# A decoder layer on eight cores: VectorE sums the next tile's squares, the leader's x is loaded first, and a norm's exponential is kept next to its logarithm

**Trace summary.** One profiled execution on the slowest core, in us unless ns is written; L12 is line 12 of the kernel. 1 busy time (PEld: TensorE's weight loads), 2 busy tenths in 40 slices (PEclk: granted clock), 3 DMA queues, 4 the chain that ended last, 5 costly groups with the idle time before them and its releaser, 6 DMA issues.

```text
span 1644.0 us, 27962 instructions; the slowest of 8 cores (1631.0 to 1644.0 us)
## 1 busy us (share of the span) xinstructions
PE 1537.0 (93%) x9454; PEld 1492.4 (91%) x9454; DVE 715.9 (44%) x1421; ACT 736.5 (45%) x1437; POOL 268.5 (16%) x512
## 2 busy tenths in 40 slices
PE   6999999899998999999989999799998998999996
PEld 5999889889997999989989999799998997889995
DVE  3331464543324643155554422573315754433136
ACT  3112665642147611275574124841138474511266
POOL 3211210112121221111112112022111110111110
PEclk9999999999998999998999999899999995999998
DMA  9865843468666796565446668399556443566661
GB/s 282 255 186 160 233 142 102 112 181 250 186 193 191 208 328 209 170 184 167 102 156 208 200 176 249 112 279 319 177 160 202 137 142 100 158 177 175 203 190 69
DMA packets 83452, 305.39 MB, mean 186 GB/s; under 512 B 9538, under 2 KB 12498, under 8 KB 82548
## 3 DMA queue, kind: packets, MB, share of 16 engines
q0 software_dynamic: 73040, 283.97, 58.4%
q1 hardware_dynamic: 10276, 19.65, 3.7%
HBM read 292.83 MB, written 10.75 MB: 185 GB/s over the span
## 4 chain that ended last, share of the span: by engine, by line
PE 79%; DMA 7%; ACT 6%; DVE 4%; issue 4%; DVEq 0%; SPq 0%; ACTq 0%; POOLq 0%; POOL 0%
PE ps_bank L472 78%; DMA sb_wring<-f2a 3%; DMA sb_wring<-f2b 2%; ACT L519 2%; DMA sb_wring<-f1b 1%; ACT sb_xnB L519 1%; DVE sb_hB L522 1%; DVE sb_xnB L522 1%; DMA sb_ngl<-ngl 1%; ACT sb_ta L519 1%; PE ps_bank L496 1%; ACT sb_WA L519 1%; PE ps_bank L504 0%; ACT sb_sqB L519 0%; DVE sb_WA L527 0%
## 5 line engine op out<-in xcount | busy, mean ns | idle before, releaser
L472 PE MATMUL ps_bank<-sb_xnA,sb_wring 128*128 128x344 f32 x2208 | 410.6, 332 | 19.0 <-DVE sb_WA L527 8.6
L472 PE MATMUL ps_bank<-sb_xnB,sb_wring 128*128 128x344 f32 x2208 | 396.6, 323 | 6.6 <-ACT sb_xnB L519 5.7
L472 PEld LDWEIGHTS ps_bank<-sb_xnA,sb_wring 128*128 128x128 f32 x2208 | 370.1, 197 | 27.2 <-issue 26.0
L472 PEld LDWEIGHTS ps_bank<-sb_xnB,sb_wring 128*128 128x128 f32 x2208 | 358.2, 190 | 13.5 <-issue 13.1
L472 PE MATMUL ps_bank<-sb_WA,sb_wring 128*128 128x344 f32 x1872 | 330.7, 323 | 11.4 <-DVE sb_WA L527 4.7
L472 PE MATMUL ps_bank<-sb_WB,sb_wring 128*128 128x344 f32 (+1 forms) x1904 | 333.7, 320 | 1.7 <-DVE sb_wring L522 1.0
L472 PEld LDWEIGHTS ps_bank<-sb_WA,sb_wring 128*128 128x128 f32 x1872 | 301.6, 189 | 17.8 <-issue 17.5
L472 PEld LDWEIGHTS ps_bank<-sb_WB,sb_wring 128*128 128x128 f32 x1904 | 309.1, 190 | 2.6 <-issue 2.4
L607 POOL DMA_DIRECT2D sb_wring<-f2a x132 | 69.7, 528 | 367.1 <-PE ps_bank L472 334.9
L519 ACT ACT_TABLE_LOAD x91 | 116.8, 1283 | 27.4 <-DMA sb_ngl<-ngl 14.4
L607 POOL DMA_DIRECT2D sb_wring<-f1a x132 | 69.7, 535 | 290.7 <-PE ps_bank L472 280.7
(11 more groups left out here) (198 smaller groups left out, 1647.6 us busy)
## 6 DMA issues: line engine op xcount, KB each, us to landing
sb_wring<-f1a POOLq DMA_DIRECT2D x132, 512.0 KB, 10.0
sb_wring<-f2a POOLq DMA_DIRECT2D x132, 512.0 KB, 5.5
sb_wring<-f1b POOLq DMA_DIRECT2D x48, 704.0 KB, 5.5
sb_wring<-f2b POOLq DMA_DIRECT2D x48, 704.0 KB, 5.3
sb_wring<-wca POOLq DMA_DIRECT2D x24, 512.0 KB, 6.8
sb_wring<-wo POOLq DMA_DIRECT2D x24, 512.0 KB, 5.6
sb_wring<-wpg POOLq DMA_DIRECT2D x24, 512.0 KB, 7.3
sb_wring<-wg POOLq DMA_DIRECT2D x12, 512.0 KB, 6.7
```

What stands on the lines that cost most here:

```text
L472: ins = e.matmul(out.ap, a.ap, b.ap, start=(first and i == 0), stop=(last and i == n_ - 1))
```

**Timings so far.**

| | before |
|---|---|
| time, median of 3 runs | 1643.7 us (1640.93 to 1648.77) |
| profiled execution: its time, span of the slowest core | 1645.65 us, 1644.0 us |
| spans of the cores | 1631.0 to 1644.0 us, mean granted TensorE clock 0.967 to 0.975 |
| TensorE matmul busy | 1537.0 us, 93% |
| VectorE busy | 715.9 us, 44% |
| ScalarE busy | 736.5 us, 45%; 91 activation table loads, 116.8 us |
| DMA | 305.39 MB, mean 186 GB/s |
| chain that ended last | PE 79%, DMA 7%, ACT 6%, DVE 4%, issue 4% |

**Computes.**

```python
def rms_norm(x, g):
    return x * rsqrt(mean(x * x, axis=-1) + EPS) * g

def swiglu(x, w_gate, w_up, w_down):
    return (silu(x @ w_gate) * (x @ w_up)) @ w_down

def decoder_layer(x, p, s0, conv0, ng, ...):
    h = x + 0.5 * rms_norm(swiglu(rms_norm(x, ng[0]), f1_gate, f1_up, f1_down), ng[1])
    mix, s_new, conv_new = token_mixer(rms_norm(h, ng[2]), s0, conv0, ...)
    h = h + rms_norm(mix, ng[3])
    h = h + 0.5 * rms_norm(swiglu(rms_norm(h, ng[4]), f2_gate, f2_up, f2_down), ng[5])
    gate = sigmoid(rms_norm(h, ng[6]) @ w_ple_gate)
    return h + rms_norm((p @ w_ple_proj) * gate, ng[7]), s_new, conv_new
```

**Modification.** The diff does four things. (1) In the ple stage the squares of the next x are no longer summed block by block by eight matmuls in a held bank: the first two squares stay in a buffer of two blocks, each later pair is added to it by one VectorE addition of 688 columns, and two matmuls at the end of the stage sum the two blocks, in a bank that is asked for only then. (2) The pending loads of the norm gains and of stream A's first x are put out before anything else, and the scheduler's model gives a wide load on SyncE a share of the memory link, where it gave it a flat 3 us. (3) Every exponential with scale -0.5 gets 20 us of priority in the scheduler's key. (4) An operation can have two ways, on two engines; no operation of this kernel is given a second one, and those lines are left out below, as are those that put a helper in place of the same instruction.

```diff
+PAIR = 20.0
...
+            elif writes and ndma == 1 and width > 400:
+                self.link = max(self.link, start + 2.0) + 0.0018 * width
+                self.done[tok] = self.link + 0.5
             else:
                 self.done[tok] = start + 3.0
...
+            keep = P.prio
+            if func == AF.Exp and scale == -0.5:
+                P.prio += PAIR
             table = "silu" if func in (AF.Silu, AF.Tanh) else "ln" if func in (AF.Ln, AF.Exp) else None
             P.op("act", lambda e: e.activation(out=out.ap, in_=in_.ap, func=func, **kw), reads=rd, writes=[out], table=table)
+            P.prio = keep
...
+        def sqr(out, in_, eng="act"):
+            if eng == "act":
+                act(out, in_, AF.Square)
+            else:
+                tt(out, in_, in_, ALU.mult)
...
             pend, seen = [], [0]
-            bx, xq, xseen = None, [], [0]
-            if N is not None:
-                bx = yield from hold()
-
-            def xsum(keep):
-                while len(xq) > keep:
-                    mm(bx.v(0, n), [(csr.v(C_OD, C_OD + 128, r=True), xq.pop(0))], xseen[0] == 0, xseen[0] == 7)
-                    xseen[0] += 1
-
             def xprep(c):
                 xr = S.W.v((10 + c) * n, (11 + c) * n)
-                q = S.W.v((18 + c % 4) * n, (19 + c % 4) * n, r=True)
-                act(q, xr, AF.Square)
-                ts(S.W.v((10 + c) * n, (11 + c) * n, r=True), xr, gvec(0, c), None, ALU.mult, None)
-                xq.append(q)
+                k = 18 + c if c < 2 else 20 + c % 2
+                sqr(S.W.v(k * n, (k + 1) * n, r=True), xr)
+                scl(S.W.v((10 + c) * n, (11 + c) * n, r=True), xr, gvec(0, c), "dve")
+                if c % 2 and c > 1:
+                    acc = S.W.v(18 * n, 20 * n)
+                    tt(S.W.v(18 * n, 20 * n, r=True), acc, S.W.v(20 * n, 22 * n), ALU.add)
...
                 if N is not None:
-                    xsum(2)
                     xprep(m)
...
+            xq = [S.W.v((18 + k) * n, (19 + k) * n, r=True) for k in range(2)]
+            bx = yield from hold()
             yield pe(xq, [bx.v(0, n)], True)
-            xsum(0)
+            mm(bx.v(0, n), [(csr.v(C_OD, C_OD + 128, r=True), q) for q in xq])
...
         for c in range(0, 8, 2):
             load_h(streams[0], tiles[0], c)
+        P.settle(list(P.pending))
         dma_in("sp", "c_cst", cst.v(0, C_W), cst_d[:, :])
```

More of the change, by code:

```diff
@@ L58, with __init__ @@
 class Op:
-    __slots__ = ("eng", "fn", "reads", "writes", "kw", "before", "after", "prio", "due")
-    def __init__(self, eng, fn, reads, writes, kw, prio):
-        self.eng, self.fn, self.reads, self.writes, self.kw, self.prio = eng, fn, reads, writes, kw, prio
+    __slots__ = ("ways", "reads", "writes", "before", "after", "prio", "due")
+    def __init__(self, ways, reads, writes, prio):
+        self.ways, self.reads, self.writes, self.prio = ways, reads, writes, prio
         self.before, self.after, self.due = set(), [], None
@@ L165, in op @@
             return self.emit_op(eng, fn, reads, writes, **kw)
-        new = Op(eng, fn, reads, writes, kw, self.prio)
+        ways = [(eng, fn, kw)]
+        if "other" in kw:
+            ways = [(eng, fn, {"dur": kw.get("dur")}), kw["other"]]
+        new = Op(ways, reads, writes, self.prio)
         for o in self.pending:
@@ L176, in settle, with emit_pending @@
                 self.settle(sorted(o.before, key=self.pending.index))
-                self.emit_pending(o)
-    def emit_pending(self, o):
+                self.emit_pending(o, min(range(len(o.ways)), key=lambda w: self.free[o.ways[w][0]]))
+    def emit_pending(self, o, way):
         self.pending.remove(o)
@@ L182, in emit_pending @@
             a.before.discard(o)
-        self.emit_op(o.eng, o.fn, o.reads, o.writes, **o.kw)
+        eng, fn, kw = o.ways[way]
+        self.emit_op(eng, fn, o.reads, o.writes, **kw)
     def pick(self):
@@ L190, in pick @@
             if o.due is None:
[L191 to L197, removed]
+                o.due = [self.ready(w[0], o.reads, o.writes) for w in o.ways]
+            for way, (eng, fn, kw) in enumerate(o.ways):
+                due, free = o.due[way], self.free[eng]
+                t = max(due, free)
+                tab = kw.get("table")
+                turn = SWITCH if tab is not None and tab != self.table else 0.0
+                late = max(0.0, t - min(max(d, self.free[w[0]]) for d, w in zip(o.due, o.ways)))
+                key = (t + turn if due > free + 0.15 else free, due - o.prio + turn + late)
+                if best is None or key < best[0]:
+                    best = (key, t, o, way)
         return best
@@ L536, in ts, with scl @@
                 P.op("dve", lambda e: e.tensor_scalar(out=out.ap, in0=in0.ap, scalar1=sc, scalar2=s2, op0=op0, op1=op1), reads=rd, writes=[out])
+        def sqr(out, in_, eng="act"):
[3 more added lines that the diff above has]
+                tt(out, in_, in_, ALU.mult)
+        def scl(out, in_, g, eng="act"):
+            if eng == "act":
+                act(out, in_, AF.Identity, scale=g)
+            else:
+                ts(out, in_, g, None, ALU.mult, None)
         def cp(out, in_, eng="dve"):
@@ L748, in boundary @@
                 q = nsq(S, n, True)
-                act(q, hp, AF.Square)
+                sqr(q, hp)
                 for k in range(2):
-                    act(xv(S, c + k, n), hv(S, c + k, n), AF.Identity, scale=gvec(gpre, c + k))
+                    scl(xv(S, c + k, n), hv(S, c + k, n), gvec(gpre, c + k))
                 nxt += [half_of(q, n, 0), half_of(q, n, 1)]
@@ L772, in evac @@
             act(q, bank.v(0, n), AF.Square)
-            act(raw(S, m, n), bank.v(0, n), AF.Identity, scale=gvec(g, m, half))
+            scl(raw(S, m, n), bank.v(0, n), gvec(g, m, half))
             if m in (1, 3, 5):
@@ L878, in conv_tail @@
             cp(u.v(0, 2), carry.v(c * 2, c * 2 + 2), "act")
-            act(y1.v(0, npr), u.v(0, npr), AF.Identity, scale=w0)
+            scl(y1.v(0, npr), u.v(0, npr), w0)
             stt(y2.v(0, npr), u.v(1, 1 + npr), w1, y1.v(0, npr), ALU.mult, ALU.add)
@@ L1269, in enter @@
             for c in range(8):
-                act(xv(S, c, n), hv(S, c, n), AF.Identity, scale=gvec(0, c))
+                scl(xv(S, c, n), hv(S, c, n), gvec(0, c))
                 q = nsq(S, n)
-                tt(q, hv(S, c, n), hv(S, c, n), ALU.mult)
+                sqr(q, hv(S, c, n), "dve")
                 nxt.append(q)
@@ L1355, in out @@
                     flush(S, n, pend, seen, 8, 3)
-                    sqr = nsq(S, n)
-                    act(sqr, omr(False), AF.Square)
-                    pend.append(sqr)
+                    q2 = nsq(S, n)
+                    sqr(q2, omr(False))
+                    pend.append(q2)
                 later(gate)
@@ L1428, in build_program @@
             if soon is not None and soon[1] <= now + LOOK:
-                P.emit_pending(soon[2])
+                P.emit_pending(soon[2], soon[3])
                 continue
```

**After the run.** New time over old: 0.993, so faster.

The kernel took 1634.13 us (median of 7 runs, 1631.22 to 1637.93). Its ratio to the kernel before, of runs on the same chip, is 0.993 with a 95% interval of 0.9903 to 0.9956: about 11.5 us faster.

The account below looks back on a forecast made before the run. The prediction took TensorE to bound the kernel and summed -6 us (start), -3 (sums) and -3 (pairs with the bank) to -12, giving 1632 us, 8 times in 10 between 1621 and 1643.

Parts of the forecast that it names:

- 6 us for the start: Kernel start: with gains and A's x issued first, the steady feed begins some 6 us earlier, not 8; counted -6.
- 3 us for the matmuls of the sum: Ple stages of four tiles: six of eight matmuls fall away, 24 x 0.158 = 3.8 us; TensorE often waits, so -3.
- 3 us for the pairs with the freed bank: Ple-stage norms: no ScalarE operations (0.65 us) between logarithm and exponential; with shorter waits from the free bank, -3 us.
- the x of the leader (stream A) and the gains there by 6 to 8 us: Kernel start: issued first, gains and A's x should both be there by 6 to 8 us.
- TensorE at work around 9: Kernel start: TensorE starts around 9 us; before, the leader's products started at 17.37 us.
- the load that went out at 12.84 us goes out at about 15 or 16: Kernel start: the third weight block's load waits for B's later x, going out at about 15 or 16 us.
- The way to the other side: VectorE additions and late bank delay norms, 3 us in four tiles; late third block cancels start: about 1653 us; slower 0.08.
- all orders are written anew: Whole kernel: the scheduler rewrites all orders, moving waits by several microseconds either way; no term in the sum.

**Why the prediction was right in its sum, and wrong in its terms.**

The prediction added three terms, 6 us for the start, 3 us for the matmuls of the sum, and 3 us for the pairs with the freed bank, and came to 1632 us. The kernel took 1634.13 us, 0.7% (0.44 to 0.97%) faster than before. That the sum held was luck: two terms were too large, one was too small, and a loss of some 9 us was not in it.

**The main cause is the new sum of squares.** Alone in the kernel before it took 1626.55 us, a ratio of 0.9873 (0.985 to 0.9895). With the old sum put back into the kernel after, the rest of the change brings 0.9979 (0.9954 to 1.0004), nothing that can be told from noise. In the two ple stages that prepare a next tile the kernel after is 7.6 us faster (56.5 and 60.6 us before, 54.5 and 55.0 after); the sum alone gives 8.6 us there. Most of this is shown in the second stage: with the old sum put back it takes 59.6 us, while the first takes 54.7 and so stays short without the new sum. Of the rest that the sum alone brings, 7.0 us lie around the second mixer, where no square of the next x is summed; there the scheduler found another order.

**The new sum, not the bank, inside the ple stages.** With VectorE's additions but the bank held through the stage, the two stages are still 6.9 us shorter than before; giving the bank free brings 1.7 us more. The 24 matmuls that the sum no longer needs are worth 24 x 0.158 = 3.8 us. The prediction counted 3 us for them because TensorE often waits there; this term was too small. But the number of matmuls alone does not set the gain: the scheduler's fillers took their place, so that the whole kernel issues 9455 matmuls after and 9454 before (9414 with the sum alone, 105 of them fillers). With the bank held the second ple stage even has more matmuls than before, and is 5.1 us shorter. TensorE's waits did not shrink either: in the second ple stage it stood 10.1 us before and 9.6 after (median of the cores), while its busy time fell from 51.0 to 45.4 us. The time at half clock shrank there, from 10.2 to 6.8 us, and to 3.4 with the sum alone (mean clock 0.92, 0.94 and 0.97). As half the work of such time is lost, that is an estimated 1.7 us of the 5.6 that the stage gained. In the first ple stage the clock did not rise (0.92 before, 0.91 after). How much of the gain is matmuls, how much clock and how much order was not separated, and what shortened the first stage stays open. Outside the ple stages the freed bank also went with another order of the second mixer, 138.8 against 146.1 us, when it was the only difference; and there it was worth most: alone in the kernel before, the new sum gave 0.9873 with the bank freed and 0.9947 with it held.

**The start: 1.6 us, not 6.** The prediction had the x of the leader (stream A) and the gains there by 6 to 8 us, TensorE at work around 9, and the steps that failed are the landing of that x and "the load that went out at 12.84 us goes out at about 15 or 16". The gains were there at 3.28 us, but the leader's four loads, issued within 1.84 us, took 4.6 to 12.0 us to land, the last at 14.95 us. The first two weight blocks (issued from 2.21 us) landed among them. The first products waited for a weight block (4.72 and 1.81 us), and the first came at 12.48 us instead of 17.37 (9.6 to 12.8 us over the cores, 17.0 to 18.5 before). The Trainium skill, "DMA: Bandwidth & Descriptors", section "Issuing engines are not separate DMA queues", says that transfers started by different engines run on the same 16 DMA engines and interleave. This trace agrees: on every core, before and after, the loads that SyncE and GpSimd issued in the first 7 us landed in one order, that of their issue. So with the leader's x in front, the other stream's x was all there at 18.54 us instead of 12.31. The third weight block, which waits for it, went out at 19.07 us and landed at 25.26 instead of 22.76. That moved the gate: before, the block lay ready and TensorE came to it at 26.02 us; after, TensorE was done with the first two blocks at 24.48 us and waited for the third until 25.39. A start 4.9 us earlier became 0.6 us at the third block. Because the weight loads were held, the profiled core moved 5 GB/s from 19 to 21 us (5 to 143 over the cores), where before it moved 269. The rows of before had shown the size of it: the other stream's x, issued first at 1.06 us, let the weight load go only at 12.84. The way to the other side that the prediction named, a third weight block so late that the start wins nothing, came half true.

**The pairs: nothing.** Splits fell from 15 to 3 of 48 pairs, as foreseen, and a split of those that are gone had put up to 1.1 us between the two operations, where an unsplit pair has 0.09. But without the priority the kernel's ratio was 0.9921, with it 0.993; where the link model was off it was 0.9871 without and 0.9875 with it. So no part of the gain can be put down to the splits.

**What was missing: the change of the scheduler's model gives back about 9 us.** The prediction said that all orders are written anew and that waits move by several microseconds either way, but gave this no sign and no size. Taking the model's branch for wide loads out of the kernel after brought 0.9875 (0.9838 to 0.9912), as good as the sum alone. With the same branch as the only difference, and the pairs off, it was 0.9871 without the branch and 0.9921 with it. The branch moves no byte. It tells the scheduler that x lands later and that the link is longer taken. At the start this is nearer to what the chip does (4.6 to 12.0 us for the leader's loads, where the old model has 3), and the 128th product comes 1.0 us earlier for it (40.4 against 41.4 us). Later it leads to another order, in which the stretch around the second mixer takes 146.5 us instead of 141.0, with a wait of 2.5 us until VectorE had a gate ready; TensorE stands 10.6 us there instead of 7.1 (median of the cores). That this stretch has two kinds of order, about 146 and 139 to 141 us, shows over ten kernels; five of each. It is not tied to the branch alone. The sum in a held bank without the branch got the slow order. The kernel after without its load order got the quick one, but lost 6.5 us at the start; with the bank held it got the quick one too (140.8 us), but lost 5.1 us behind the second ple stage and came to 0.9954. So the cost of the branch is shown for this kernel, with and without the pairs, and is no fixed price. Which choice of the scheduler tips it was not tried.

**What to carry to other kernels.**

When a program-writing scheduler orders the work, time a change to its model apart from a change to the work: here the work gained 1.3%, a third of it by a new order elsewhere, and the model, though nearer to the chip at the start, gave back half a per cent. Moving a small reduction from the bounding engine to one that is 44% busy paid more here than its matmuls (8.6 us in two stages for 24 matmuls worth 3.8), even in stages where the bounding engine waits; a part of it was less time at the lower clock, and the rest was not taken apart. Where a scheduler fills waits with matmuls of no use, count those apart before pricing the ones that were saved. Before counting on an earlier start, ask which transfer the steady feed will wait for and which bytes were issued ahead of it: moving one load to the front moves another back.

**What the runs showed of the hardware.**

Loads landed in the order of their issue, across two queues, and late: in the first 7 us every load issued on SyncE's and GpSimd's queues landed in that order on all cores, before and after. After, the four loads of 344 KB each, issued within 1.84 us from 1.51 us on, landed 4.6 to 12.0 us after their issue, while 1 MB of weights on another queue and the next 1.4 MB on the same queue were under way. Before, the norm gains of 32 KB, issued at 2.90 us behind the other stream's x, landed 11.37 us later; after, issued first, they took 2.2 us. The core after moved 219 GB/s in the first 20 us and 273 GB/s in the 22 us behind them.

After waits of some microseconds TensorE's clock was granted at half (1.2 GHz) for a while: in the second ple stage before, with waits of 2.4 and 5.4 us that ended at 1031.07 and 1050.54 us, the profiled core's clock records show two stretches at 0.5 (from 1032.4 us for 3.4 us and from 1049.5 us for 6.8 us). With the sum alone the same stage, in which no single wait is over 2.04 us, ran at 1.00 throughout on the profiled core, and at 0.97 on six of the other seven.
